# Selection with a short count of rounds for the narrowest query block, and latent queries projected first

**Trace summary.** How to read it: one execution, slowest core, us unless ns; L and a number is a source line. 1 busy time by engine, 2 the same in 40 slices (tenths; PEclk the granted TensorE clock), 3 DMA queues, 4 the chain that set the end, 5 groups by cost and what they waited for, 6 DMA issues and landing times. The chain is left out here.

```text
span 3763.9 us, 41980 instructions
## 1 busy us (share of the span) xinstructions
PE 3388.4 (90%) x16962; PEld 2677.9 (71%) x16962; DVE 1717.5 (46%) x2689; ACT 1133.5 (30%) x1777; POOL 977.1 (26%) x414
## 2 busy tenths in 40 slices
PE   4999977998999799999999678889999787889998
PEld 3887744876888588888888566257888563568887
DVE  5995556755331322345510896542211467632211
ACT  2222323324443422122131113323222322543322
POOL 0001310442444222322332002013444221024443
PEclk8999988998999899999999778889999888899999
DMA  4232421542323222343421001012233110012332
GB/s 175 94 101 79 151 65 46 184 162 91 97 98 94 74 79 85 117 135 127 142 68 56 1 1 51 1 47 82 96 110 94 56 52 26 1 57 86 99 96 84
DMA packets 91197, 315.98 MB, mean 84 GB/s; under 512 B 10742, under 2 KB 12534, under 8 KB 90234
## 3 DMA queue, kind: packets, MB, share of 16 engines
q1 hardware_dynamic: 88060, 303.69, 25.3%
q10 hardware_dynamic: 2944, 9.60, 0.7%
HBM read 311.16 MB, written 2.10 MB: 83 GB/s over the span
## 5 line engine op out<-in xcount | busy, mean ns | idle before, releaser
L245 POOL TENSOR_TENSOR terms<-streams,terms 128x1024 fp32r<-128x1024 f32 (+2 forms) x410 | 976.9, 2383 | 2764.4 <-ACT terms L233 2764.4
L455 PE MATMUL bank<-terms,terms 128*128 128x512 f32 (+2 forms) x4016 | 1506.8, 375 | 61.0 <-DVE terms L699 17.8
L456 PE MATMUL bank<-terms,terms 128*128 128x512 f32 (+2 forms) x4016 | 1498.6, 373 | 0.0
L457 PE MATMUL bank<-terms,terms 128*128 128x512 f32 (+2 forms) x4016 | 1495.8, 372 | 0.0
L233 ACT ACTIVATE terms<-streams 128x1024 fp32r<-128x1024 f32 (+1 forms) x462 | 475.6, 1030 | 1842.2 <-PE bank L457 1664.5
L455 PEld LDWEIGHTS bank<-terms,terms 128*128 128x128 f32 x4016 | 763.8, 190 | 216.7 <-issue 65.7
L457 PEld LDWEIGHTS bank<-terms,terms 128*128 128x128 f32 x4016 | 764.5, 190 | 131.5
L456 PEld LDWEIGHTS bank<-terms,terms 128*128 128x128 f32 x4016 | 765.6, 191 | 126.2
L1556 DVE TENSOR_TENSOR stage<-stage,bank 128x256 f32<-128x256 f32 (+1 forms) x88 | 54.6, 622 | 597.7 <-ACT stage L1546 597.7
L1063 DVE SCALAR_TENSOR_TENSOR arena<-arena,vec 128x512 f32<-128x512 f32 x240 | 162.6, 748 | 0.2
L1539 DVE TENSOR_TENSOR terms<-stage,terms 128x512 fp32r<-128x512 f32 (+1 forms) x66 | 115.9, 1759 | 0.0
(11 more groups left out here) (310 smaller groups left out, 3038.9 us busy)
## 6 DMA issues: line engine op xcount, KB each, us to landing
streams<-in_ffn_w SPq DMA_DIRECT2D x104, 512.0 KB, 3.5
streams<-in_w_mod SPq DMA_DIRECT2D x72, 512.0 KB, 3.6
streams<-in_w_up SPq DMA_DIRECT2D x44, 512.0 KB, 3.5
streams<-in_w_gu SPq DMA_DIRECT2D x44, 512.0 KB, 3.6
streams<-in_w_ada SPq DMA_DIRECT2D x32, 512.0 KB, 3.5
streams<-in_w_down SPq DMA_DIRECT2D x32, 512.0 KB, 3.5
streams<-in_w_v SPq DMA_DIRECT2D x24, 512.0 KB, 3.8
streams<-in_ffn_w SPq DMA_DIRECT2D x24, 384.0 KB, 3.4
```

The lines of the kernel that those rows point to most:

```text
L245: gp.tensor_tensor(self.low(m), self.raw(n), self.high(m), ALU.subtract).then_inc(self.low_made.sem, 1)
L455: pe.matmul(out, high[:, at], x_high, start=kk == start, stop=False)
L456: pe.matmul(out, high[:, at], x_low, start=False, stop=False)
L457: mm = pe.matmul(out, low[:, at], x_high, start=False, stop=kk == kts - 1)
```

**Old kernel.**

| what | us |
|---|---|
| median of 3 runs | 3765.47 (3764.24 to 3767.09) |
| the profiled execution | 3765.76, its span 3763.9 |
| TensorE busy over the span | 3388.4 (90%) |
| VectorE busy over the span | 1717.5 (46%) |
| latent stage: first matmul, first matmul of the attention behind | 3136.28, 3194.95 |
| in it: first query projection | 3150.71 |
| in it: from one query projection to the next at the full clock | 2.58 |
| VectorE's last round in the values pass ends, its first in the latent stage begins | 3126.74, 3136.28 |
| from one MAX8 to the next, 144, 272, 400, 528 columns | 0.75, 1.01, 1.28, 1.55 |
| VectorE idle ahead of the step's score sums, four steps from 3013 to 3052 | 4.9, 3.6, 4.8, 4.7 |
| granted TensorE clock, 3160 to 3170 and 3180 to 3190 | 0.50, 1.00 |

**Computes.**

```python
logits = jnp.einsum('bqhd,bkd->bqhk', qib, k_idx) * idx_scale
score = jnp.einsum('bqh,bqhk->bqk', wib, jax.nn.relu(logits))
score = jnp.where(causal[None], score, -jnp.inf)
_, sel = lax.top_k(score, topk)          # topk = min(256, 512 // 4) = 128
valid = sel <= qpos[None, :, None]
...
q = (rmsnorm_3(c_q, q_norm_g) @ w_uq).reshape(b, tp, MLA_HEADS, MLA_QK_DIM)      # latent queries, then rope
kv = (rmsnorm_3(c_kv, kv_norm_g) @ w_ukv).reshape(b, tp, MLA_HEADS, MLA_NOPE_DIM + MLA_V_DIM)
```

**Patch.** Of 144 keys, 128 are kept and 16 left out. For the first block the kernel now finds the 16 smallest scores in two rounds, not the 128 largest in sixteen: the head weights of that block get the other sign, the mask is subtracted, the scores are written in reverse order (so that ties fall as before), and the comparison at the end is turned round. The other blocks keep 16 rounds each. The 50 rounds are spread anew: 31 in the mixing stage, the other 19 in the values pass, none in the latent stage. The latent stage projects the queries first, then the keys and values, and the turn for query n stands two outputs or more behind its projection.

```diff
--- before.py
+++ after.py
@@ -2481,7 +2481,8 @@
 A3_TOP = A3_WI + QB * 8
 SHARED3 = [(0, T3 // 2), (T3 // 2, T3)]
 OWN3 = [(META, T3)]
-ROUNDS = TOPK // 8
+DROPPED = (WIDTH[0] - TOPK) // 8
+ROUNDS = [DROPPED] + [TOPK // 8] * (QB - 1)
 
 
 def rotations(k):
@@ -2526,6 +2528,10 @@
         at = A3_SC + BIAS_AT[b]
         return self.k.arena[:, at:at + WIDTH[b]]
 
+    def ordered(self, b):
+
+        return self.score(b) if b else self.score(b)[:, ::-1]
+
     def bias(self, b):
         at = A3_BIAS + BIAS_AT[b]
         return self.k.arena[:, at:at + WIDTH[b]]
@@ -2539,8 +2545,10 @@
 
     def weighted_read(self, dve):
         dve.wait_ge(*self.weighted(1))
-        dve.tensor_scalar(flat(self.w_i), self.k.bank[4][:, :8 * QB], float(8 ** -0.5), None, ALU.mult
-                          ).then_inc(self.weighted.sem, 1)
+        for a, b, sign in ((0, 1, -1.0), (1, QB, 1.0)):
+            ins = dve.tensor_scalar(flat(self.w_i[:, a:b, :]), self.k.bank[4][:, 8 * a:8 * b], sign * float(8 ** -0.5),
+                                    None, ALU.mult)
+        ins.then_inc(self.weighted.sem, 1)
         dve.wait_ge(*self.weighted(2))
 
     def scores(self, pe, n):
@@ -2575,7 +2583,7 @@
 
     def add(self, dve, n):
         b, g = self.units[n]
-        s = self.score(b)
+        s = self.ordered(b)
         dve.wait_ge(*self.rectified(self.upto[n + 1]))
         for e in range(2):
             x, w = self.relus[:, n % 2, e, :WIDTH[b]], self.w_i[:, b, 2 * g + e:2 * g + e + 1]
@@ -2587,21 +2595,21 @@
             dve.wait_ge(*self.added(2 * n + e + 1))
         if g == 3:
             d = s[:, QUERY[b]:]
-            self.link(dve, dve.tensor_tensor(d, d, self.k.neg[:, :], ALU.add))
+            self.link(dve, dve.tensor_tensor(d, d, self.k.neg[:, :], ALU.add if b else ALU.subtract))
 
     def rounds(self, dve, n):
 
-        upto = min(self.taken + n, QB * ROUNDS)
-        for m in range(self.taken, upto):
-            b, last = m // ROUNDS, m % ROUNDS == ROUNDS - 1
+        turns = [(b, m == ROUNDS[b] - 1) for b in range(QB) for m in range(ROUNDS[b])]
+        for b, last in turns[self.taken:self.taken + n]:
             s, out = self.score(b), self.bias(b)
             self.link(dve, dve.max(self.top, s))
             self.link(dve, dve.match_replace(s, self.top, s, PICKED))
             if last:
-                self.link(dve, dve.tensor_scalar(out, s, 2.0 * MASKED, -1.0e30, ALU.is_gt, ALU.mult))
+                self.link(dve, dve.tensor_scalar(out, self.ordered(b), 2.0 * MASKED, -1.0e30,
+                                                 ALU.is_gt if b else ALU.is_lt, ALU.mult))
                 d = out[:, QUERY[b]:]
                 self.link(dve, dve.tensor_tensor(d, d, self.k.neg[:, :], ALU.add))
-        self.taken = upto
+        self.taken = min(self.taken + n, len(turns))
 
 
 class Mixing(Pass):
@@ -2611,7 +2619,7 @@
 
     roped_tiles = [1, 2, 3, 4, 5, 9, 10, 11, 12, 13, 14, 15, 16]
     units_after = {4: (0, 2), 5: (2, 4), 6: (4, 6), 7: (6, 8), 8: (8, 10), 9: (10, 12), 10: (12, 14), 11: (14, 16)}
-    rounds_after = {8: 3, 9: 3, 12: 4, 13: 4, 14: 3, 15: 3, 16: 3}
+    rounds_after = {8: 4, 9: 4, 10: 2, 11: 2, 12: 3, 13: 4, 14: 4, 15: 4, 16: 4}
 
     def __init__(self, k, src, ready):
         self.k, self.r = k, k.a(A3_R, 17, T3)
@@ -2873,8 +2881,7 @@
     k.dve_done.counted(2 * N)
 
 
-def stage_latent(k, selection):
-
+def stage_latent(k):
 
     r = k.a(A3_R, 17, T3)
     qm, km = k.a(A3_QM, 8, SEQ), k.a(A3_KM, 8, T3)
@@ -2885,9 +2892,8 @@
     half = T3 // 2
     w_uq = k.a(B3_UQ, 2, 768)
     w_k, w_v = k.arena[:, B3_UKV:B3_UKV + 512], k.arena[:, B3_UKV + 512:B3_UKV + 1024]
-    outs = [("k", h, c) for h in range(HEADS3) for c in range(2)] + [("v", t, 0) for t in range(len(KEYS))]
-    first = len(outs)
-    outs += [("q", h, 0) for h in range(HEADS3)]
+    outs = [("q", h, 0) for h in range(HEADS3)]
+    outs += [("k", h, c) for h in range(HEADS3) for c in range(2)] + [("v", t, 0) for t in range(len(KEYS))]
     made, kept, turned, swapped, cosined, roped, shared = k.more[5:12]
     B = k.bank
     with k.nc.Block() as block:
@@ -2896,7 +2902,7 @@
             def turn(n):
 
                 if n:
-                    pe.wait_ge(*kept(first + n))
+                    pe.wait_ge(*kept(n))
                 if n >= 2:
                     pe.wait_ge(*swapped(n - 1))
                 if n:
@@ -2922,11 +2928,12 @@
                     lo, hi = KEYS[h]
                     mm = pe.matmul(b[:hi - lo, :], r[:, 8, lo:hi], w_v, start=True, stop=True)
                 mm.then_inc(made.sem, 1)
-                if n == first:
+                if n == 1:
                     pe.wait_ge(*swapped(1))
-                if n > first:
-                    turn(n - first)
-            turn(HEADS3)
+                if n == 2:
+                    turn(1)
+                if n >= 4 and n % 2 == 0 and n // 2 <= HEADS3:
+                    turn(n // 2)
         @block.scalar
         def _(act):
             for n, (kind, h, c) in enumerate(outs):
@@ -2945,7 +2952,6 @@
                 act.activation(km[64:96, h, :], r[64:96, 0, :], ACT.Copy)
         @block.vector
         def _(dve):
-            selection.rounds(dve, QB * ROUNDS)
             for n in range(HEADS3 + 1):
                 x = qm[:96, n - 1, :] if n else r[64:96, 0, :]
                 at = slice(0, 96) if n else slice(64, 96)
@@ -2965,8 +2971,7 @@
                 dve.wait_ge(*swapped(n + 1))
                 dve.wait_ge(*cosined(n + 1))
                 dve.tensor_tensor(x, x, t, ALU.add).then_inc(roped.sem, 1)
-    for s, m in ((made, len(outs)), (kept, len(outs)), (turned, 9), (swapped, 9), (cosined, 9), (roped, 9),
-                 (selection.linked, selection.links)):
+    for s, m in ((made, len(outs)), (kept, len(outs)), (turned, 9), (swapped, 9), (cosined, 9), (roped, 9)):
         s.counted(m)
 
 
@@ -3011,7 +3016,9 @@
     values = values_three(k, lambda kk, t: src(kk, KEYS[t]), lambda dve, m: selection.rounds(dve, 5))
     k.bank_set, k.bank_turn = range(8), 0
     run(k, before + [norm, mixing, Over(mixing), values, LoadLatent(k)])
-    stage_latent(k, selection)
+    stage_latent(k)
+    assert selection.taken == sum(ROUNDS)
+    selection.linked.counted(selection.links)
     v, vm = k.a(A3_V, len(KEYS), 512), k.a(A3_VM, len(KEYS), 512)
     rows = [b - a for a, b in KEYS]
 
```

**Forecast.** VectorE was taken as bound at the end of mixing and, through leftover rounds holding up TensorE, in the latent stage. Mixing 8 us more and latent stage 17 less made 9 us less: 3756.5 us, range 3750 to 3763.

**Outcome.** The kernel needs nearly the same time, 0.31% less.

| what | before | after |
|---|---|---|
| median of 8 runs, us | 3765.31 (3762.29 to 3776.02) | 3755.41 (3750.5 to 3760.38) |
| ratio, 95% interval | | 0.9969 (0.996 to 0.9978) |
| span of the profiled execution | 3763.9 | 3754.4 |
| VectorE busy | 1717.5 | 1700.1 |

A forecast was written before the change was run, and what follows sets the result against it.

The forecast's parts named there:

- The latent stage, forecast as 17 us less: Latent stage, 58.7 us before: without rounds, TensorE bounds it at about 41.5 us, copies bare at the end; gain 17.
- The mixing stage, forecast as 8 us more: Last four mixing slots: rounds grow from 3 to 3.3 us to 4.9 to 5.1 each, all reaching the path; 8 us.
- the gain run unchanged to the end: Dense layers behind: TensorE's, so the 9 us gain should hold to the end, giving 3756.5 us.
- The other side: Added rounds delay mid-mixing rotations and scores, values pass becomes VectorE's: 20 us or more against 17, 3769 us; no own chance.

**Why the forecast held, and which of its terms did not.**

**The main cause.** VectorE finds the best 128 keys of each query by rounds of a search and a replacement. 21 such rounds stood at the head of its queue in the latent stage, 32.7 us of work, and TensorE waited 17.3 us for the rotation behind them. The change moved them into the mixing stage and the values pass, ahead of the latent stage, and the stage fell from 58.7 to 42.3 us. Moving them alone, with all 64 rounds, the largest sought in each block and keys first, gave 3749.6 us against 3765.2 of the kernel before, at least what the whole change gave (3755.4; the runs of the two overlap). So moving the rounds is enough for the whole gain.

**The latent stage, forecast as 17 us less.** It was 16.4. The forecast added up keys and values of 14.5 us, eight query periods of 2.58 us, 1 us of waits and 4.4 us of ScalarE's copies, come bare at the end, and put the sum at 41.5 us; these terms give 40.5. The trace has 42.3: 37.0 us to the end of TensorE's last matmul, where the terms give 36.1, and 5.3 us of idle TensorE behind it, the copies and about 1 us more. The kinds of work were right; the slip in the sum brought the forecast nearer to the measured time.

**The mixing stage, forecast as 8 us more: this step failed.** The forecast took every added microsecond of rounds in the last four steps for a microsecond of path, because VectorE went from one rotation to the next with hardly a gap. It cost 3.3 us. Part of VectorE's busy time was a wait: the cosine product of each rotation (up to 128x528 elements) took 2.5 us where it took 0.70 at other times, ending 0.56 us after a pass of GpSimd, a subtraction of 2.4 us on weights. With more rounds ahead of it the product came after the pass, and four products gave back 1.7 to 1.8 us each. One wait came new: the 128-column addition that closes a finished block took 2.38 us beside a pass, in place of 0.29. Added rounds 8, products -7, this addition +2: about 3, as measured. With GpSimd's pass made twice in the kernel before, the addition behind the product took 2.70 us in place of 0.69 and ended 0.55 us after the second pass, which shows that the waits are GpSimd's; the values pass began 2.9 us later, and the kernel took 3770.6 us.

The 7.6 us from one rotation to the next were TensorE's step as well: its turns kept that distance after the change, while VectorE fell 4 us behind, and only the last turn had to wait, 4.3 us in place of 0.2. The first matmul behind it gave back some of that, waiting 3.1 us in place of 4.9.

The Trainium skill, "SBUF — State Buffer", section "Who interferes with whom", says that a VectorE instruction with two SBUF inputs contends with a GpSimd instruction that reads SBUF, and that the one that issues second blocks until the first is done. The traces agree: the product with both inputs in SBUF took 2.5 us beside a pass of GpSimd and 0.70 us apart from one, while a pair of products with one input in PSUM (`bank`, where matmuls write) took 0.76 us, as elsewhere, from 3073.49 on, though a pass began at 3073.59.

**The clock behind the stage: not in the sum.** The forecast let the gain run unchanged to the end. The first attention took 65.15 us in place of 62.35, because TensorE stayed at 1.2 GHz for some 27 us of it, not 17. It did so in all three kernels without rounds in the latent stage (65.14 to 65.22 us), and not in two that kept the rounds there: 62.47 us with queries first alone, and 63.03 with GpSimd's pass doubled, where the clock rose after some 21 us. The length of the idle time just ahead does not part them: it was 3.5 us in the kernel before, and 3.5 us too in the two long ones that projected the keys first. Each of these is one profiled execution, and no run changed what stood ahead to see the clock follow. What decides when the clock rises stays open.

That 9 us were forecast and 9.9 measured (9.5 between the two spans) is luck in part: the mixing term was 4.7 us too large, and the attention's 2.8 us and the 0.6 us less in the latent stage, in no term of the sum, made up for most of it.

**The two other parts of the change.** The forecast gave them no share of their own. Projecting the queries first cost 3.5 us: with keys first the changed kernel's stage took 38.8 us. TensorE then idled 3.5 us in place of 5.3 at the end, since ScalarE's 4.4 us of copies run under the last rotations; the other 1.7 us were saved in TensorE's work ahead of that, and why is not shown. Queries first alone on the old kernel made the stage 13.4 us longer (3785.3 us), since keys and values had been the work that filled the rounds' time. The short count saved 14 rounds, 10.4 us of VectorE, but those had room in idle stretches: with keys first in both, the time from a fixed point in the mixing stage to the end was 684.1 us with 64 rounds and 683.8 with 50. With 28 of the 64 rounds in the middle of the mixing stage, where the kernel before had 10, the time across it was 60.29 us against 60.21.

The short count alone, with the old places for rounds, was not run. It would have left 7 rounds of 528 columns in the latent stage, which at 1.55 us each is an estimated 11 us, less than the 14.4 us of keys and values ahead of the first query. So it might have removed the wait as well; the runs show that the gain does not need it, not that it could not have brought it.

**The other side.** The feared case, rounds holding up the middle of the mixing stage and the values pass, did not come. VectorE's four long gaps in the middle, 4.9, 3.6, 4.8 and 4.7 us (the first two ahead of score sums, the other two ahead of a rotation), shrank to 3.1, 1.8, 2.9 and 2.6. VectorE ended its rounds in the values pass at 3136.9, ahead of the stage's start at 3140.24, and the pass took 33.2 us as before.

**What to carry to other kernels.**

Ask first where an engine's work stands in its queue, and only then how much of it there is: rounds ahead of something that another engine awaits cost all of their length that this engine cannot fill with other work (17.3 of 32.7 us here, 27.2 with that work moved behind them), and in idle slots they cost nothing that was measured; in the last four steps, where the queue had hardly a gap, 8 us of added rounds cost 3.3. Once the rounds had moved, the shorter algorithm bought nothing more. Once such a block is gone, try the order around it again, each part alone; here projecting the queries first cost 3.5 us. A row that is several times longer than the same form elsewhere may be a wait counted as work: look at what the other engines do at its end before taking that engine for full.

**What the hardware showed that was not expected.**

- A wait of VectorE for GpSimd is in the duration of the instruction, not in idle time (2.5 us in place of 0.70), and it can undo itself: a VectorE that falls 4 us behind misses the next pass. Four doubled passes of 2.4 us cost 2.9 us, and four steps with 8 us of added rounds 3.3.
- MAX8 and MATCH_REPLACE8 did not wait: in the stretch of GpSimd's pass from 3081.82 to 3084.21 they took 0.58 and 0.56 us, as elsewhere. A TENSOR_SCALAR of 128x272, with one input, did wait: it took 1.58 us beside a pass and 0.30 apart from one.
- The clock granted in the first attention was half for some 17 us in the kernel before and some 27 us in three others, though the attention is the same and TensorE was busy in all 8.00 us of the window 3198.51 to 3206.51, at 0.50 throughout. Three kernels in which a wait had gone had 2.8 us more in this later stage, against the 16.4 that the stage before it gained; that the one brings the other is not shown.
